# The l2 norm of q and k, moved from a stage of its own into v's half of the delta rule's input projection

### What is the reference?

```python
def l2_norm(x):
    return x * lax.rsqrt(jnp.sum(x * x, axis=-1, keepdims=True) + RMS_EPS)

def gated_deltanet(h, w_in, w_conv, ...):
    proj = h @ w_in
    qkv, z, beta_pre, a_pre = jnp.split(proj, ...)
    qkv = causal_conv_silu(qkv, w_conv)          # 4 taps over time, then SiLU
    q, k, v = jnp.split(qkv, [GDN_QK_DIM, 2 * GDN_QK_DIM], axis=-1)
    q = l2_norm(q.reshape(b, t, 8, 128)) * (128 ** -0.5)
    k = l2_norm(k.reshape(b, t, 8, 128))
    ...
    o = chunk_gated_delta_rule(q, k, v, g, beta)
```

### What does the change do?

The norm's stage is taken out of all engines' lists. The statistics of the 16 heads (`dve_l2_stats`) come after the first half block of v, their rows on PE inside the second one, the two roots on ACT behind it and their low part on DVE ahead of the third. From the third half block of v on, PE spreads three heads (four in one case) right after each projection, into the same two pairs of banks, and DVE multiplies them right after that half block's convolution and weight split. The loads and splits of two of the delta rule's z half blocks move: the split of `HB_GDN_OUT + 1` goes into the delta rule's stage, and the load of `HB_GDN_OUT + 2` behind two other DMAs of it. The memsets of POOL go into the projection's stage, and the two mask loads stand at its end on ACT.

```diff
+            pe.sem_inc(S("head_all"), 2)
@@ pe_gdn_in
-            project(HALF_IN, 1)
-            with pe.Fori(HALF_IN + 1, 2 * HALF_IN) as i:
-                project(i, 0)
-                project(i, 1)
+            project(HALF_IN, 1, during=((1, KT // 2), lambda: pe_l2_rows(pe)))
+            for i in range(HALF_IN + 1, 2 * HALF_IN):
+                for s in range(2):
+                    project(i, s)
+                    pe_l2_tiles(pe, i, s)
+
+        L2_TILES = {(HALF_IN + 1, 0): range(0, 3), (HALF_IN + 1, 1): range(3, 6), (HALF_IN + 2, 0): range(6, 9),
+                    (HALF_IN + 2, 1): range(9, 12), (HALF_IN + 3, 0): range(12, 16), (HALF_IN + 3, 1): ()}
...
+        def pe_l2_tiles(pe, i, s):
+            pe.wait_ge(S("head_lo"), 1)
+            pe.wait_ge(S("head_st"), 16)
+            for n in L2_TILES[i, s]:
+                pe.wait_ge(S("head_out"), n + 1)
+                for bank, t0, tn in FULL:
+                    for part in l2_roots[1:]:
+                        mm = pe.matmul(ps[:, 4 + 2 * (n % 2) + bank, 0:tn], head_one[0:16, n:n + 1].to_broadcast([16, P]), part[0:16, t0:t0 + tn],
+                                       start=part is l2_roots[1], stop=part is l2_roots[2])
+                mm.then_inc(S("head_all"), 1)
+
+        def act_l2_roots(act):
+            act.activation(head_one[0:16, :], ident[0:16, 0:16], ACT.Copy).then_inc(S("head_st"), 16)
+            act.wait_ge(S("head_rows"), 1)
+            for to in l2_roots[:2]:
+                act.activation(cols(to[0:16], FULL), ps[0:16, 6:8, 0:T // 2], ACT.Sqrt).then_inc(S("head_rstd"), 1)
+
+        def dve_l2_stats(dve):
+            dve.sem_inc(S("head_out"), 2)
...
+        def dve_l2_tiles(dve, i, s):
+            for n in L2_TILES[i, s]:
+                x = cols(qkv[:, n], FULL)
+                dve.wait_ge(S("head_all"), n + 3)
+                dve.scalar_tensor_tensor(x, x, prm("l2_gain", n), ps[:, 4 + 2 * (n % 2):6 + 2 * (n % 2), 0:T // 2], ALU.mult, ALU.mult)\
+                    .then_inc(S("head_out"), 1)
@@ dve_gdn_in
+            for i in range(HALF_IN, 2 * HALF_IN):
                 for s in range(2):
-                    convolved(i, s)
+                    if (i, s) == (HALF_IN + 1, 0):
+                        dve_l2_low(dve)
+                    convolved(i, s, split=(i, s) != (2 * HALF_IN - 1, 1))
+                    if (i, s) == (HALF_IN, 0):
+                        dve_l2_stats(dve)
+                    if i > HALF_IN:
+                        dve_l2_tiles(dve, i, s)
@@ act_gdn
             scaled(0)
+            act_split(act, HalfBlock(HB_GDN_OUT + 1))
             act_split(act, HalfBlock(HB_GDN_OUT + 2))
@@ dve_gdn
             matrices(0)
+            dve_split(dve, HalfBlock(HB_GDN_OUT + 1))
             z_out(0, 0)
@@ sp_gdn
-            next_load(HB_GDN_OUT + 1)
...
+            sp.wait_ge(S("w_lo"), HB_GDN_OUT)
             cum_rows(0)
-            next_load(HB_GDN_OUT + 2)
+            next_load(HB_GDN_OUT + 1)
...
             blocks_in(0)
+            next_load(HB_GDN_OUT + 2)
@@ stages of the engines
-                lambda: (act_gdn_masks(act), act_split(act, HalfBlock(HB_GDN_OUT + 1)), act_headnorm(act, 0, 0, 16, l2_roots, FULL)),
-                lambda: dve_headnorm(dve, 0, 0, 16, l2_roots, qkv, 0, FULL, 1.0, lambda i: prm_dyn("l2_gain", i), split=HalfBlock(HB_GDN_OUT + 1)),
-                lambda: pe_headnorm(pe, 0, 0, 16, l2_sq, l2_roots, FULL, sums=False),
```

More of the change, by code:

```diff
@@ L154, in build_program @@
         head_stat = con.take("head_stat", [P, 96])
-        head_st = [con.take(f"head_st{c}", [P, 8], F32R) for c in range(2)]
+        head_one = con.take("head_one", [P, 16], F32R)
+        head_st = [head_one[:, 8 * c:8 * c + 8] for c in range(2)]
         xa_hi = at("xa_hi", [P, KT, T], SB_XA, F32R)
@@ L468, in pe_headnorm @@
             mm.then_inc(S("head_rows"), 1)
-            if base == 0:
-                pe.sem_inc(S("head_all"), 2)
             pe.wait_ge(S("head_lo"), turn + 1)
@@ L513, in dve_headnorm @@
             x = head_stat[0:size, 0:n * len(chunks) * heads]
-            if turn == 0:
-                dve.sem_inc(S("head_out"), 2)
             dve.wait_ge(S("head_sums"), base + n)
@@ L668, in pe_gdn_in, with project @@
         def pe_gdn_in(pe):
-            def project(i, s):
-                pe_hb(pe, gdn_hb(i, s), xa_hi, xa_lo, FULL, "conv_x", i * 4 + 2 * s)
+            pe.sem_inc(S("head_all"), 2)
+            def project(i, s, during=None):
+                pe_hb(pe, gdn_hb(i, s), xa_hi, xa_lo, FULL, "conv_x", i * 4 + 2 * s, during=during)
             def sums(i, s, ahead=0):
@@ new lines, in pe_l2_rows @@
+        def pe_l2_rows(pe):
+            chunks, size = token_chunks(FULL)
+            pe.wait_ge(S("head_inv"), 2)
+            for j, (bank, a, _) in enumerate(chunks):
+                mm = pe.transpose(ps[0:16, 6 + bank, a:a + size], head_stat[0:size, 16 * j:16 * j + 16], ident[0:size, 0:size])
+            mm.then_inc(S("head_rows"), 1)
+        def pe_l2_tiles(pe, i, s):
[8 more added lines that the diff above has]
+                mm.then_inc(S("head_all"), 1)
@@ new lines, in act_l2_roots @@
+        def act_l2_roots(act):
[4 more added lines that the diff above has]
+        def dve_l2_stats(dve):
+            chunks, size = token_chunks(FULL)
+            x = head_stat[0:size, 0:16 * len(chunks)]
+            dve.sem_inc(S("head_out"), 2)
+            dve.wait_ge(S("head_sums"), 16)
+            dve.tensor_scalar(x, ps[0:size, 4, 0:16 * len(chunks)], 1.0, EPS, ALU.mult, ALU.add).then_inc(S("head_inv"), 1)
+            dve.wait_ge(S("head_inv"), 1)
+            dve.reciprocal(x, x).then_inc(S("head_inv"), 1)
@@ new lines, in dve_l2_low @@
+        def dve_l2_low(dve):
+            root_, hi, lo = (x[0:16] for x in l2_roots)
+            dve.wait_ge(S("head_rstd"), 2)
+            dve.tensor_tensor(lo, root_, hi.bitcast(F32), ALU.subtract).then_inc(S("head_lo"), 1)
+        def dve_l2_tiles(dve, i, s):
[4 more added lines that the diff above has]
+                    .then_inc(S("head_out"), 1)
@@ L726, in act_gdn_in @@
                     convolved(i, s, True)
-            with act.Fori(HALF_IN, 2 * HALF_IN - 1) as i:
+            for i in range(HALF_IN, 2 * HALF_IN):
                 for s in range(2):
-                    convolved(i, s, False)
-            for s in range(2):
-                convolved(2 * HALF_IN - 1, s, False, split=s == 0)
+                    convolved(i, s, False, split=(i, s) != (2 * HALF_IN - 1, 1))
+                    if (i, s) == (HALF_IN, 1):
+                        act_l2_roots(act)
         def dve_gdn_in(dve):
@@ L770, in dve_gdn_in @@
             dve_gdn_gates_tokens(dve)
-            with dve.Fori(HALF_IN, 2 * HALF_IN - 1) as i:
+            for i in range(HALF_IN, 2 * HALF_IN):
                 for s in range(2):
-                    convolved(i, s)
-            for s in range(2):
-                convolved(2 * HALF_IN - 1, s, split=s == 0)
+                    if (i, s) == (HALF_IN + 1, 0):
[5 more added lines that the diff above has]
+                        dve_l2_tiles(dve, i, s)
         def by_chunk(x):
@@ L836, in act_gdn_masks @@
         def act_gdn_masks(act):
+            act.wait_ge(S("norm_lo"), KT)
             act.dma_start(g_maskU[0:CH], A["mask_u"][:, 4:4 + MERGES, :]).then_inc(S("in"), 16)
@@ L1290, in sp_gdn @@
             sp.wait_ge(S("g_set"), 16 * (N_BLK + 3))
+            sp.wait_ge(S("w_lo"), HB_GDN_OUT)
             cum_rows(0)
-            next_load(HB_GDN_OUT + 2)
+            next_load(HB_GDN_OUT + 1)
             for name in ENGINES:
-                sp.wait_ge(S("stage_" + name), 2)
+                sp.wait_ge(S("stage_" + name), 1)
             decay_rows(0)
@@ L1326, in sp_gdn @@
             for name in ENGINES:
-                sp.wait_ge(S("stage_" + name), 3)
+                sp.wait_ge(S("stage_" + name), 2)
             sp.dma_start(z_b[:, :, :], scr_z[N_Z:2 * N_Z].rearrange("n p t -> p n t")).then_inc(S("z_in"), 16)
@@ L2320, in _ @@
             for step in [
-                lambda: (pool_gdn_gates(pool), pool_norm(pool, 0, FULL)),
-                lambda: (pool.memset(g_diag[:, :, :], 0.0).then_inc(S("set"), 1), pool.memset(qkv[:, :, T:TP], 0.0).then_inc(S("set"), 1),
+                lambda: (pool_gdn_gates(pool), pool_norm(pool, 0, FULL), pool.wait_ge(S("gates_z"), 2),
+                         pool.memset(g_diag[:, :, :], 0.0).then_inc(S("set"), 1), pool.memset(qkv[:, :, T:TP], 0.0).then_inc(S("set"), 1),
                          pool.memset(g_S[:, :, :], 0.0).then_inc(S("set"), 1)),
@@ L2353, in _ @@
             for step in [
-                lambda: (act_split(act, HalfBlock(2)), act_norm_stats(act, 0, FULL), act_gdn_in(act)),
-                lambda: (act_gdn_masks(act), act_split(act, HalfBlock(HB_GDN_OUT + 1)), act_headnorm(act, 0, 0, 16, l2_roots, FULL)),
+                lambda: (act_split(act, HalfBlock(2)), act_norm_stats(act, 0, FULL), act_gdn_in(act), act_gdn_masks(act)),
```

### What did one profiled run look like?

The page is one execution under the profiler, slowest core; times in us unless marked ns, Lnnn a source line. Parts: engine busy times, 40 slices in busy tenths (PEclk is TensorE's granted clock), DMA queues, the critical chain, the costliest instruction groups (busy, mean ns, idle before and its releaser), DMA issues.

```text
span 2755.6 us, 40042 instructions
## 1 busy us (share of the span) xinstructions
PE 2570.0 (93%) x16152; PEld 2254.5 (82%) x16152; DVE 1409.2 (51%) x1925; ACT 849.9 (31%) x1251; POOL 237.1 (9%) x186
## 2 busy tenths in 40 slices
PE   6998999888999999989997999998997788899998
PEld 6997999888999999989886888886884445688886
DVE  6676655552554443542464666766216364534433
ACT  5322443434332222322222322223223354322322
POOL 1000222220010000100100100002003100100001
PEclk9997999896999999999886999998997899899999
DMA  3222433332122222222101344543220000122221
GB/s 127 82 86 66 104 87 81 85 68 79 62 91 93 84 85 91 92 93 77 46 0 46 128 162 168 185 152 105 100 92 16 0 0 15 61 100 98 91 92 62
DMA packets 91971, 230.92 MB, mean 84 GB/s; under 512 B 59994, under 2 KB 61612, under 8 KB 67668
## 3 DMA queue, kind: packets, MB, share of 16 engines
q1 hardware_dynamic: 86320, 197.04, 22.3%
q10 hardware_dynamic: 5540, 32.30, 3.4%
HBM read 217.67 MB, written 11.64 MB: 83 GB/s over the span
## 4 chain that ended last, share of the span: by engine, by line
PE 84%; DVE 9%; ACT 3%; issue 2%; DMA 1%; DVEq 0%; ACTq 0%; POOL 0%; POOLq 0%; SPq 0%
PE ps L289 64%; PE ps L453 2%; PE ps L479 1%; PE ps L967 1%; PE ps L293 1%; PE ps L2173 1%; PE ps L950 1%; PE ps L960 1%; PE ps L2155 1%; DMA g_EC<-scr_g 1%; PE ps L1622 1%; PE ps L1623 1%; DVE a_mx L2239 1%; DVE g_tmp L1114 1%; PE ps L979 1%
## 5 line engine op out<-in xcount | busy, mean ns | idle before, releaser
L289 PE MATMUL ps<-xa_hi,whi 128*128 128x264 f32 (+1 forms) x2512 | 654.5, 320 | 44.0 <-DVE wlo L312 19.9
L289 PE MATMUL ps<-xa_lo,whi 128*128 128x264 f32 (+1 forms) x2512 | 650.3, 318 | 0.0
L289 PE MATMUL ps<-xa_hi,wlo 128*128 128x264 f32 (+1 forms) x2512 | 648.9, 318 | 0.0
L312 DVE TENSOR_TENSOR wlo<-raw,whi 128x2048 fp32r<-128x2048 f32 x161 | 370.6, 2302 | 257.7 <-ACT whi L305 257.7
L289 PEld LDWEIGHTS ps<-xa_hi,whi 128*128 128x128 f32 x2512 | 418.6, 191 | 86.1 <-issue 32.5
L305 ACT ACTIVATE whi<-raw 128x2048 fp32r<-128x2048 f32 x161 | 307.5, 1910 | 581.4 <-PE ps L289 577.0
L289 PEld LDWEIGHTS ps<-xa_hi,wlo 128*128 128x128 f32 x2512 | 417.7, 191 | 29.8
L289 PEld LDWEIGHTS ps<-xa_lo,whi 128*128 128x128 f32 x2512 | 417.7, 191 | 29.3
L289 PE MATMUL ps<-xb_hi,whi 128*128 128x264 f32 (+1 forms) x1280 | 385.3, 342 | 7.4 <-DVE xb_lo L1739 5.6
L289 PE MATMUL ps<-xb_lo,whi 128*128 128x264 f32 (+1 forms) x1280 | 386.1, 342 | 0.0
L289 PE MATMUL ps<-xb_hi,wlo 128*128 128x264 f32 (+1 forms) x1280 | 384.3, 341 | 0.0
(11 more groups left out here) (387 smaller groups left out, 2954.1 us busy)
## 6 DMA issues: line engine op xcount, KB each, us to landing
raw<-weights SPq DMA_DIRECT2D x161, 1024.0 KB, 4.9
mod_w<-weights_mod ACTq DMA_DIRECT2D x24, 1024.0 KB, 4.9
g_EC<-scr_g SPq DMA_DIRECT2D x10, 424.0 KB, 5.1
scr_z<-z_st SPq DMA_DIRECT2D x16, 264.0 KB, 4.6
g_D<-scr_g SPq DMA_DIRECT2D x10, 371.0 KB, 5.1
scr_a<-g_AT SPq DMA_DIRECT2D x10, 318.0 KB
h<-x_in ACTq DMA_DIRECT2D x4, 528.0 KB, 8.1
z_a<-scr_z SPq DMA_DIRECT2D x4, 528.0 KB, 4.9
```

The lines of the kernel that those rows point to most:

```text
L289: mm = pe.matmul(ps[:, at_ + step * c + bank, 0:tn], w[:, hb.slot, k, c * P:(c + 1) * P], x[:, k, t0:t0 + tn], start=(k == 0 and n == 0), ...
L312: dve.tensor_tensor(wlo[:, hb.slot], raw[:, hb.raw_slot], whi[:, hb.slot].bitcast(F32), ALU.subtract).then_inc(S("w_lo"), 1)
```

### How fast was the old version?

| | before |
|---|---|
| median of 3 runs | 2756.23 us (2753.96 to 2758.89) |
| profiled execution, its own time | 2757.49 us |
| its span in the profile | 2755.6 us |
| PE busy | 2570.0 us, 93% of the span |
| DVE busy | 1409.2 us, 51% |
| ACT busy | 849.9 us, 31% |
| mean granted TensorE clock | 0.931 of full speed |
| chain that ended last: PE / DVE / ACT | 84% / 9% / 3% |

### Did it help?

Slower: a run takes 1.2% more time than it did.

The change made the kernel slower: median 2789.06 us (2783.35 to 2798.41, four runs) against 2755.10 us (2750.43 to 2758.89, four runs), a ratio of 1.0122 (95% interval 1.0105 to 1.0140), 34 us. The profiled execution took 2783.35 us, the lowest of its four; that of the kernel before took 2757.49 us, so the two traces lie 26 us apart and not 34.

The account below looks back on a forecast made before the run. PE, in order, was taken to be held after each projection by the third head, waiting on DVE's list. Sum: 2756 - 25 (norm's stage gone) + 38 (PE held) + 3 (clock, masks, z weights) = 2772 us, range 2760 to 2784.

Parts of the forecast that it names:

- the main mechanism: After projections, PE waits for the third head's banks: about 7.5 us in each of five half blocks, 38 us in all.
- the colder clock: PE, mostly idle in the gaps, runs at a lower granted clock: 0 to 6 us added.
- the opening of the delta rule: From last projection to z: starts 7.7 us after instead of 32.5, 25 us saved; later masks and z weights 0 to 2.
- The other side: PE not held by the third head, only 8 us of matmuls added: 2739 us; chance of faster 0.08.

### Why was the prediction right in direction and half of the size?

Forecast was 2772 us (2760 to 2784), slower by 16 us; measured was 2789 us, slower by 34 us. The direction and the main mechanism held; two side costs were sized too low, and the time lies above the range. A projection here is the 96 matmuls of one half block of 256 weight columns, and a gap is the time from the end of one projection to the start of the next.

- **The main cause, and it was forecast.** PE spreads three or four heads into two pairs of PSUM banks right after each projection. The third needs the pair of the first, which VectorE frees only after this half block's convolution (3.7 us from the projection's end), the weight split (2.2 us) and the head itself (0.7 us). PE works its list in order, so the next projection waits. The forecast gave 38 us for five such gaps, the trace gives 40.1 us. With only the third and fourth heads moved into the middle of the next projection the kernel took 2749.0 us, 40 us less than with the change as made, 0.9980 of the kernel before: that wait, with the clock that it costs, is the loss. With the heads put ahead of the weight split on VectorE the gaps were 28.3 us and the kernel took 2771.6 us.
- **The step that failed: the colder clock was sized at 0 to 6 us, and that with the masks at about 3 us in the middle.** It was sized from the first z half blocks of the kernel before, 1.1 us lost once after the norm's stage. But the five projections behind the gaps lost 1.5 to 2.9 us each, 10.4 us in all, at a granted clock of 0.80 to 0.89. With 44 unused matmuls in each gap, so that PE stood nowhere there, the clock was 1.00, the projections took 59.7 us in place of 69.1, and the kernel 2775.2 us. Of the clock's two levels, 1.2 and 2.4 GHz, 1.00 is the upper and 0.50 the lower; read in stretches of 1 us, the first of these projections began at 0.50 and ended at 1.00. The Trainium skill ("TensorE: Matmul & The Clock Gate", "What's actually happening") says that the engine's clock is held at the lower rate by default and released by activity. The trace agrees: 1.00 with the gaps filled, 0.80 to 0.89 behind empty ones.
- **The second term that failed: the opening of the delta rule.** The forecast took 25 us back there, with 0 to 2 us against it for the delta rule's two mask loads and the z weights together, which come later in the changed kernel. Its start was right: the first z half block began 6.4 us after the last projection (298.93 us after 292.56 us; forecast 7.7 us). But the time from the last projection to the end of the second z half block fell from 57.1 to 37.3 us, by 19.8 us only. GpSimd's first step waited for a mask that was issued only at the stage's end and landed 6.56 us later; before, the masks had some 25 us of the norm's stage to land in. Behind that step the z weights' split came late, PE stood for 4.0 us, and the second z half block ran at a clock of 0.81 (14.34 us). With the two mask loads issued earlier alone, this stretch took 30.4 us, 26.7 us less than before, and the kernel 2780.7 us: so the 25 us were there, and the late masks took 6.9 us of it. That the transfers had lost the time that hid them could be read off the diff, but it was not priced from a row.
- **Sum.** Forecast 38 + 3 - 25 = 16 us. Measured up to the end of the second z half block: 40.1 + 10.4 + 1.0 - 19.8 = 31.7 us, where the 1.0 us stands ahead of the first gap. Most of the miss lies in the 3 us that the forecast gave the clock and the masks: they measured 10.4 + 6.9 = 17.3 us. The other 2 us of the 34 are not placed; the unchanged program behind this stretch took 2449.0 to 2465.6 us in the six traces, so they are within its spread.
- **The other side.** The strongest way to a faster kernel was said to be that PE isn't held by the third head, at 2739 us. With the hold removed by moving that head it took 2749.0 us, with the masks still late, and heads and projections together a little dearer than 0.122 us a matmul: 0.145 us for the heads' (1.16 us for 8).

### What carries over to other kernels?

When work is moved into another loop to fill an engine, follow each buffer of it round: what frees it, and what stands ahead of that in the freeing engine's list. An in-order engine that asks for a third buffer out of two waits for that list's tail, every time round; here asking for it inside the next projection was worth 40 us. Price an idle gap of TensorE twice, as the gap and as the slower matmuls behind it (here 1.5 to 2.9 us behind each gap), and when a stage is taken out, look for transfers that it was hiding.

### What was not expected of the hardware?

- Matmuls that do nothing useful paid for themselves: 44 in each of five gaps, 220 in all, brought the ratio to the kernel before from 1.0122 (1.0105 to 1.0140) down to 1.0068 (1.0047 to 1.0089).
- A shorter gap did not cost less clock. With the heads ahead of the weight split on VectorE, so with gaps of 5.2 to 6.5 us in place of 7.9 to 8.7 us, the projections behind them were still 68.7 us in place of 69.1. In the first of the shorter gaps the granted clock was 1.00 throughout, and it was the projection behind it that ran at 0.87; with the longer gap it was 0.78 in the gap and 0.88 behind it. Read in stretches of 1 us, the clock fell to 0.50 at 188.4 us with the shorter gap, as the projection began, and between 187.3 and 188.3 us with the longer one, where PE still waited. So the drop can fall behind the idle time that brings it on, in work that has no wait of its own, and with the longer gap part of the slow time fell into a wait, where it cost little. How much shorter a gap would have to be to keep the clock wasn't tried.
- A load of 43.9 KB, the second of the two masks, took 6.56 us from issue until GpSimd's wait ended, with the 131.7 KB of the other mask issued just ahead of it and a 424 KB load 0.6 us behind; the same held in the three experiments that left it there (6.23 to 6.52 us). How long it takes by itself wasn't measured.
